# New SBUF slots for the sample group's buffers in a fused decoder layer

## The edit

The sample tiles get slots from five regions (a: 0-19, t: 20-31, b: 32-43, e: 44-68, c: 69-91) instead of one running count from slot 0. The squares of the sample norm go to the second weight buffer instead of sb1, and its statistics to ss1 (which the prompt's first stage uses) instead of ss (which its last stage uses).

```diff
-        sa_ctr = [0]
-
-        def SA(n, dtype, pattern=None, **kw):
-            t_ = P.at(sa_ctr[0], n, dtype, pattern, **kw)
-            sa_ctr[0] += n
+        regs = {"a": [0, 20], "t": [20, 32], "b": [32, 44], "e": [44, 69], "c": [69, 92]}
+
+        def SA(n, dtype, pattern=None, reg="c", **kw):
+            lo, hi = regs[reg]
+            assert lo + n <= hi, (reg, lo, n, hi)
+            t_ = P.at(lo, n, dtype, pattern, **kw)
+            regs[reg][0] = lo + n
             return t_
-        hTs = SA(1, BF16)
+        xts = SA(2, F32, reg="a")
+        xns = SA(1, BF16, reg="a")
+        sm1 = SA(1, F32, reg="a")
+        hTs = SA(1, BF16, reg="e")
...
-        projS = SA(12, F32)
+        projS = SA(12, F32, reg="e")
...
-        tokS = SA(12, F32)
-        wts = [SA(6, BF16) for _ in range(2)]
-        rowsA = SA(8, F32)
-        rowsB_slot0 = sa_ctr[0]
-        rowsB = SA(8, F32)
-        upad_s = SA(1, BF16)
+        tokS_slot0 = regs["t"][0]
+        tokS = SA(12, F32, reg="t")
+        wts = [SA(6, BF16, reg="e") for _ in range(2)]
+        rowsA = SA(8, F32, reg="a")
+        rowsB_slot0 = regs["a"][0]
+        rowsB = SA(8, F32, reg="a")
+        upad_s = SA(1, BF16, reg="b")
...
-        xpad_s = SA(4, BF16)
+        xpad_s = SA(4, BF16, reg="c")
...
-        dgs = SA(1, BF16, "p (a b) -> p a b", a=8)
         GGs = SA(2, F32)
-        xts = SA(2, F32)
-        xns = SA(1, BF16)
-        sm1 = SA(1, F32)
         sm2 = SA(1, F32)
...
-        P.stt("dve", sb1[0:64, 0:1024], xts[0:64, :], 1.0, xts[0:64, :], ALU.mult, ALU.mult, accum=ss[0:64, 0:1])
-        P.act(ss[0:64, 1:2], ss[0:64, 0:1], AF.Ln, bias=epsb[0:64, 0:1], scale=1.0 / D)
-        P.act(ss[0:64, 2:3], ss[0:64, 1:2], AF.Exp, scale=-0.5)
-        P.ts("dve", xns[0:64, :], xts[0:64, :], ss[0:64, 2:3], None, ALU.mult)
+        P.stt("dve", wts[1][0:64, 0:1024], xts[0:64, :], 1.0, xts[0:64, :], ALU.mult, ALU.mult, accum=ss1[0:64, 0:1])
+        P.act(ss1[0:64, 1:2], ss1[0:64, 0:1], AF.Ln, bias=epsb[0:64, 0:1], scale=1.0 / D)
+        P.act(ss1[0:64, 2:3], ss1[0:64, 1:2], AF.Exp, scale=-0.5)
+        P.ts("dve", xns[0:64, :], xts[0:64, :], ss1[0:64, 2:3], None, ALU.mult)
...
-        tokS8 = P.at(13, 8, F32)
+        tokS8 = P.at(tokS_slot0, 8, F32)
```

More of the change, by code:

```diff
@@ L1205, in build_nc @@
-        rowsB = SA(8, F32)
-        upad_s = SA(1, BF16)
+        tokS_slot0 = regs["t"][0]
[5 more added lines that the diff above has]
+        upad_s = SA(1, BF16, reg="b")
         ups3 = upad_s.v(upad_s.ap[:, 0:544].rearrange("p (a b) -> p a b", a=16))
-        xpad_s = SA(4, BF16)
+        xpad_s = SA(4, BF16, reg="c")
         xps4 = xpad_s.v(xpad_s.ap[:, 0:3584].rearrange("p (c a b) -> p c a b", c=32, a=16))
-        xact_s = SA(2, BF16, "p (a b) -> p a b", a=32)
@@ L1211, in build_nc @@
[L1211 to L1217, removed]
+        xact_s = SA(2, BF16, "p (a b) -> p a b", reg="b", a=32)
+        zs_s = SA(1, BF16, "p (a b) -> p a b", reg="b", a=16)
@@ L1218, in build_nc @@
+        ycv_s = SA(1, F32, "p (a b) -> p a b", reg="b", a=8)
+        sgt_s = SA(1, BF16, "p (a b) -> p a b", reg="b", a=16)
+        vt_s = SA(1, BF16, "p (a b) -> p a b", reg="b", a=16)
+        yn_s = SA(1, BF16, "p (a b) -> p a b", reg="b", a=16)
+        gbs_s = SA(1, F32, "p (a b) -> p a b", reg="b", a=8)
+        mrg_s = SA(1, BF16, "p (a b) -> p a b", reg="b", a=16)
+        dgs = SA(1, BF16, "p (a b) -> p a b", reg="b", a=8)
         Dcs = SA(4, BF16)
         Dcs3 = Dcs.v(Dcs.ap[:, 0:3968].rearrange("p (a b) -> p a b", a=31))
-        dgs = SA(1, BF16, "p (a b) -> p a b", a=8)
@@ L1234, in build_nc @@
         dts = SA(1, F32)
-        assert sa_ctr[0] <= NSLOT, sa_ctr[0]
         P.tag = "S1"
         P.dma("sp", xts[0:64, :], xs_in)
-        P.stt("dve", sb1[0:64, 0:1024], xts[0:64, :], 1.0, xts[0:64, :], ALU.mult, ALU.mult, accum=ss[0:64, 0:1])
-        P.act(ss[0:64, 1:2], ss[0:64, 0:1], AF.Ln, bias=epsb[0:64, 0:1], scale=1.0 / D)
-        P.act(ss[0:64, 2:3], ss[0:64, 1:2], AF.Exp, scale=-0.5)
-        P.ts("dve", xns[0:64, :], xts[0:64, :], ss[0:64, 2:3], None, ALU.mult)
+        P.stt("dve", wts[1][0:64, 0:1024], xts[0:64, :], 1.0, xts[0:64, :], ALU.mult, ALU.mult, accum=ss1[0:64, 0:1])
+        P.act(ss1[0:64, 1:2], ss1[0:64, 0:1], AF.Ln, bias=epsb[0:64, 0:1], scale=1.0 / D)
+        P.act(ss1[0:64, 2:3], ss1[0:64, 1:2], AF.Exp, scale=-0.5)
+        P.ts("dve", xns[0:64, :], xts[0:64, :], ss1[0:64, 2:3], None, ALU.mult)
         pt = P.psb(2)
```

## What the kernel has to compute

```python
h = rmsnorm(x, g_pre) * (1.0 + scale[:, None]) + shift[:, None]
proj = h @ w_in                                   # 1024 -> 11296
conv_val, conv_glu, conv_gate, z, xbc, dt_raw, m_conv, m_ssm = split_cols(proj, IN_SIZES)
u = conv_val * jax.nn.sigmoid(conv_glu)
u, new_conf_buf = causal_dwconv(u, conf_buf, conf_dw_w, conf_dw_b)      # width 31
u = jax.nn.silu(layernorm(u, conf_ln_g, conf_ln_b)) * jax.nn.silu(conv_gate)
branch_conv = u @ w_conf_out
xbc, new_ssm_buf = causal_dwconv(xbc, ssm_buf, ssm_dw_w, ssm_dw_b)      # width 4
y, new_h = ssd_scan(xs, dt, a, bm, cm, ssm_h, chunk)                    # states 32 x 64 x 128
...
branch_ssm = y @ w_ssm_out
merged = jax.nn.sigmoid(m_conv) * branch_conv + jax.nn.sigmoid(m_ssm) * branch_ssm
o = merged @ w_o
return x + gate[:, None] * rmsnorm(o, g_post), new_conf_buf, new_ssm_buf, new_h
```

## Where the time went without the edit

| | before |
|---|---|
| time, median of 2 runs | 2848.79 us (2842.87 to 2854.72) |
| profiled execution's own time | 2846.21 us |
| its span on the slowest core | 2844.7 us (all cores 2807.7 to 2844.7) |
| PE busy | 1970.2 us, 69% |
| DVE busy | 1279.7 us, 45% |
| ACT busy | 1022.8 us, 36% |
| issue to landing of a y_prompt store, 512 KB, median | 3.5 us |

### Profiler output for the unedited kernel

How to read it: one execution, slowest core, us unless ns; L and a number is a source line. 1 busy time by engine, 2 the same in 40 slices (tenths; PEclk the granted TensorE clock), 3 DMA queues, 4 the chain that set the end, 5 groups by cost and what they waited for, 6 DMA issues and landing times.

```text
span 2844.7 us, 36016 instructions; the slowest of 8 cores (2807.7 to 2844.7 us)
## 1 busy us (share of the span) xinstructions
PE 1970.2 (69%) x10437; PEld 984.6 (35%) x10584; DVE 1279.7 (45%) x2346; ACT 1022.8 (36%) x1915; POOL 507.5 (18%) x505
## 2 busy tenths in 40 slices
PE   0968878853886985588797658869944752347774
PEld 0943333321443432244342223324412541223332
DVE  0039961242677224378532535562234005455552
ACT  0046631333665124467313355541242222312221
POOL 1021113320563010065111025430100000000000
PEclk9999989976998997799898879989977655555555
DMA  5498559676111212321221421012125441104444
GB/s 98 162 166 144 84 84 155 116 105 198 68 45 38 91 66 93 137 78 46 71 67 59 145 93 68 23 38 89 46 63 172 149 144 34 31 23 125 132 118 141
DMA packets 194232, 270.66 MB, mean 95 GB/s; under 512 B 94235, under 2 KB 148555, under 8 KB 187546
## 3 DMA queue, kind: packets, MB, share of 16 engines
q1 hardware_dynamic: 86554, 228.11, 24.1%
q0 software_dynamic: 103264, 31.86, 11.1%
q10 hardware_dynamic: 4224, 8.39, 1.0%
HBM read 241.02 MB, written 60.86 MB: 106 GB/s over the span
## 4 chain that ended last, share of the span: by engine, by line
PE 53%; DVE 14%; ACT 10%; issue 10%; DMA 9%; SPq 2%; POOL 2%; DVEq 1%; ACTq 0%; POOLq 0%
PE ps L195 49%; DVE arena L219 7%; ACT arena L209 5%; PE ps L200 4%; DVE arena L225 3%; DVE arena L235 3%; DMA arena<-scr 3%; ACT arena L247 2%; ACT L209 2%; SPq L267 2%; POOL arena L219 2%; DMA arena<-w_in 1%; DMA scr<-arena 1%; DMA y_prompt<-arena 1%; DMA arena<-conf_dw_w 1%
## 5 line engine op out<-in xcount | busy, mean ns | idle before, releaser
L195 PE MATMUL ps<-arena 128*128 128x512 bf16 (+8 forms) x8666 | 1694.7, 345 | 520.7 <-DVE arena L219 158.7
L195 PEld LDWEIGHTS ps<-arena 128*128 128x128 bf16 (+3 forms) x8784 | 823.0, 117 | 1369.5 <-issue 803.0
L247 ACT ACTIVATE arena<-ps 128x512 bf16<-128x512 f32 (+9 forms) x508 | 212.9, 423 | 454.6 <-PE ps L195 356.3
L219 DVE TENSOR_TENSOR arena<-arena 128x512 bf16<-128x512 f32 (+7 forms) x491 | 300.8, 621 | 121.1 <-ACT arena L209 86.4
L219 DVE TENSOR_TENSOR arena<-ps,arena 128x256 f32<-128x256 f32 (+8 forms) x293 | 169.8, 580 | 380.8 <-PE ps L195 291.8
L209 ACT ACTIVATE arena<-ps 128x512 f32<-128x512 f32 (+3 forms) x345 | 196.1, 574 | 401.6 <-PE ps L195 273.9
L209 ACT ACT_TABLE_LOAD x155 | 198.9, 1283 | 191.9 <-DVE arena L219 75.2
L219 POOL TENSOR_TENSOR arena<-tri,arena 128x512 bf16<-128x512 f32 (+1 forms) x104 | 120.4, 1164 | 822.0 <-DVE arena L235 423.4
L250 POOL COPY arena<-arena 128x12 bf16<-128x12 bf16 (+1 forms) x128 | 83.6, 653 | 894.3 <-ACT arena L247 422.2
L219 DVE TENSOR_TENSOR arena<-identb,prmT 128x512 bf16<-128x512 bf16 (+1 forms) x64 | 158.4, 2491 | 172.0 <-PE ps L195 159.2
L200 PE MATMUL ps<-identf,arena 128*128 128x128 f32 (+3 forms) x364 | 108.0, 417 | 130.0 <-DMA arena<-conf_dw_w 46.3
(11 more groups left out here) (70 smaller groups left out, 846.9 us busy)
## 6 DMA issues: line engine op xcount, KB each, us to landing
arena<-scr SPq DMA_DIRECT2D x32, 1536.0 KB, 7.0
arena<-scr SPq DMA_DIRECT2D x56, 768.0 KB, 4.2
arena<-xp SPq DMA_DIRECT2D x32, 512.0 KB, 6.7
arena<-scr SPq DMA_DIRECT2D x32, 512.0 KB, 3.7
o_ssm_s<-arena SPq DMA_DIRECT2D x128, 128.0 KB, 2.3
arena<-w_in POOLq DMA_DIRECT2D x56, 256.0 KB, 12.6
arena<-w_ada SPq DMA_DIRECT2D x6, 2048.0 KB
scr<-arena SPq DMA_DIRECT2D x8, 1536.0 KB, 5.0
```

What stands on the lines that cost most here:

```text
L195: o = self.op("pe", lambda e: e.matmul(_ap(out), lhsT=_ap(lhsT), rhs=_ap(rhs), start=start, stop=stop), r=[lhsT, rhs], w=[out])
L219: o = self.op(eng, lambda e: e.tensor_tensor(out=_ap(out), in0=_ap(in0), in1=_ap(in1), op=op), r=[in0, in1], w=[out])
L247: o = self.op("act", lambda e: e.activation(out=_ap(out), in_=_ap(in_), func=AF.Copy), r=[in_], w=[out])
```

## Timing with the edit

Faster: a run takes 0.74% less time than it did.

The changed kernel takes 0.9926 of the time of the kernel before, with a 95% interval of 0.9901 to 0.9950. By the 2849.02 us of before that is about 2828 us, or 21 us less (14 to 28 us). The profiled execution took 2829.69 us. The ratio compares undisturbed runs; the plain median over all runs, 2838.78 us, holds disturbed ones as well. Averaged over the eight cores instead of taken from the slowest, the spans of the runs so compared are 2832.0 us for the kernel before (12 runs taken along with the experiments) and 2810.5 us for the changed one (7 runs): 21.5 us less.

A forecast was written before the change was run, and what follows sets the result against it. The prediction took the 43 us handover from prompt to sample group, with TensorE nearly idle, as bounded by waits. Gains of 8, 6, 7 and 5 us sum to 26 us, less 3 us, giving 2826 us, range 2802 to 2850 us.

The forecast's parts named there:

- the sample norm leaves the path: At the sample group's start: new scratch slots free the norm from waiting on state-output buffers; 8 us gained.
- the stores of the tail get short: Prompt tail: st_conf loads before the y_prompt stores; 9.31 us transfer nears 3.5 (6 us), 9.21 us one nears 2 (7 us).
- token-major projections fill the tail: Prompt tail: token-major projections use other banks and may run there; 5 us, estimated from 10.27 us for 80 matmuls.
- 3 us are lost to later waits: Whole program, reordered statically: 3 us taken off the summed gain for what later waits absorb.
- the risk that the prediction named: SyncE's in-order queue: hoisted sample loads ahead of the prompt's last weight loads, two holding TensorE; about 2864 us.

## Looking back

### Why the prediction was right, and where it was not

The prediction was 2826 us, 23 us less than before, from four steps: the sample norm leaves the path (8 us), the stores of the tail get short because st_conf is loaded earlier (6 and 7 us), token-major projections fill the tail (5 us), and 3 us are lost to later waits. Measured were 21 us less, 14 to 28 us by the interval. Direction, place and the sum held; one step did not, and that the sum came so near is in part luck. Up to the first tap convolution the four gains measured 7.6, 6.0, 5.4 and 1.5 us, 20.5 us where 26 us were forecast; the 5.5 us too much were more than half covered by the 3 us taken off, which were for something else.

**The main cause.** The sample group started late because its norm wrote its squares into a slot that it shared with a buffer of the prompt's state stores. Moved alone, with all other slots as before, the norm brought the kernel to 0.9953 of its time (0.9941 to 0.9966) and took 13.1 us out of the stretch from a common store in the last prompt block to the y_sample store. Put back alone, in the kernel with all the new slots, it cost 14.7 us. That is somewhat more, and there the norm also waited for a last state store that landed in 7.08 us instead of 2.09 us. So about two thirds of the 21 us hang on one scratch tile and one small statistics tile. The prediction had this as two terms of 8 and 5 us, and they fit in size. Before, the first projection came 7.6 us after the last state store. After, that wait is gone, and from the last state store to the first tap convolution the kernel needs 140.0 us instead of 153.6 us: 13.6 us, 7.6 us of them this wait and the other 6.0 us, by subtraction, projections already done in the tail. TensorE's clock doesn't account for it behind the tail: from 340 to 370 us after the common store the granted clock was 0.65 before and 0.67 after on the mean of the eight cores.

**The step that failed** is the one on the stores of the tail: that the 9.31 us y_prompt transfer would come near 3.5 us and the 9.21 us piece near 2 us, 13 us together, because the st_conf rows load before the stores. The tail's end moved by 6.9 us, half of that: 5.4 us up to the last y_prompt store, near the 6 us forecast, and 1.5 us from there to the last state store, of the 7 us forecast. Four things were missed.

The two waits overlap. The 9.31 us wait is for the second of the four y_prompt stores and not for the last, and the 9.21 us piece starts at 2176.90 us, 3.5 us before the last of them (2180.43 us). It stands for the wait for st_conf, and on three of the eight cores the chain names that load itself, 11.8 to 12.9 us long, in place of both.

The projections in the tail have a price, which the prediction put at nothing. From the last y_prompt to the last state store the kernel before took 14.2 us and the changed one 12.7 us, but 9.8 us when the norm was put back, so that no projection stood between the state transposes. In the changed kernel the chain of waits runs through 22 of them, 3.67 us on the slowest core. The 2.9 us between 12.7 and 9.8 us are about half of the missing 5.5 us; the rest was not isolated.

The st_conf load was not sufficient as the reason. With it alone put back beside the stores, the stretch was 953.9 us against 953.2 us with the whole change; with the second weight tile alone put back, again 953.9 us; only with both put back did the tail's end go from 324.9 to 329.9 us and the stretch to 959.5 us. The two together are 3.4 MB, of about 5.9 MB that the DMA engines moved in the 20 us in which they were full before (251 to 338 GB/s). Either one alone fits, nearly, into time in which the tail waits for something else.

And the gain up to the last y_prompt store came in large part from VectorE's order. Before, 32 small builds, most of them of tap matrices (11.26 us), stood directly ahead of the first output tile; in the changed kernel 13 builds (4.60 us) stand between the second and the third tile and 18 behind the fourth. From the last prompt matmul to the last y_prompt store that makes 20.3 us before and 14.1 us after. With both loads late and the new order it was 16.0 us, with the loads early and the builds ahead again 14.8 us. The order alone takes off 4.3 us and the loads alone 5.5 us, and both together no more than 6.2 us: once the transfers are short, the four tiles and the builds on VectorE are the limit, with 16.7 us from the first y_prompt store to the fourth. So the 6 us came out near the forecast by a route that the prediction did not have.

**The loss of 3 us to later waits** did not come as such. The last prompt matmul ended 0.9 us later, perhaps a trace of the risk that the prediction named, that loads of the sample group stand ahead of the prompt's last weight loads. That was the way in which the time would have been 2864 us, 38 us above the one predicted. It needed TensorE to be held twice, and one such wait showed in the last merge stage: 0.58 us on core 0 and 1.42 us on core 6. Behind the sample's projections nothing was given back, since 488.3 and 489.3 us from the first tap convolution to the y_sample store are the same.

A 512 KB store took 9.31 us among the two loads in the kernel before, where stores of that size took 3.5 us in the median of its page. The Trainium skill says in "DMA: Bandwidth & Descriptors", under "Issuing engines are not separate DMA queues", that transfers, whoever starts them, run on the same 16 DMA engines and interleave. The trace agrees as far as it goes, with a DMA share of 1.00 beside that store; all transfers of this tail were started by SyncE, so it doesn't show the part on who starts them. And the way to the cause is the one of the Trainium skill's "Perfetto Trace Analysis", "Optimization Strategy": look at a gap of the engine that should be busy and find which signal ends it. Here the gap was 43 us, and the signal was the completion of a store that the sample group had no use for.

What stays open: the experiments on load times tell the parts of the tail from one profile each, and their ratios (0.9925 to 0.9932) don't differ beyond their intervals. With the norm moved in both, the new slots end the tail 9.1 us sooner (334.0 to 324.9 us). The two loads put back together return 5.0 us of that; the other 4.1 us were not isolated. The order of the builds differs there, and with the norm moved alone the norm waited for its own input, ahead of the prompt's fourth output tile on VectorE.

### What to carry to other kernels

When two phases share a memory arena, look at the first instruction of the second phase and at what it waits for: a scratch output that nobody reads can hold everything behind it, and giving it a slot that has long been free costs nothing. Loads that a shared slot pushes to the phase boundary meet there the stores of the phase that ends; count the bytes of all of them together, since one load alone may hide where two do not. And take the gain of a shorter wait down to the next limit only, read the waits on several cores, count waits that overlap once, and charge the work that moves into a wait with what it holds up there.

### What the runs showed of the hardware

TensorE's granted clock was 1.00 up to the end of the prompt's matmuls and 0.50, the lower of its levels (1.2 GHz of 2.4 GHz), from 2165 us on in the kernel before on core 0, after 5 us without a matmul; it stayed there through 2230 us, although TensorE was busy for 8.1 to 9.2 of every 10 us from 2200 us on. Core 2 of the same profile, whose projections began 337.4 us after the common store, had 0.98 from 340 to 350 us. In the changed kernel, on core 6, it was 0.50 from 2175 to 2185 us and back at 0.95 from 2185 to 2190 us, with small projections in the tail. From 320 to 330 us after the common store it was 0.83 to 1.00 on the eight cores, where all eight had 0.50 before. On core 6 it was 0.50 again from 2200 to 2210 us and 0.83 to 0.86 in the 30 us after that. No run isolated what this is worth.
